# Halving the DMA rows of a weight stream: one load per granule against two half-width loads

## The chip, the cores and the metric

The kernel runs on the 8 cores of one Trainium2 chip. Each core computes its own slice of 32 of the 256 sequence positions; the cores exchange nothing, and every core loads all weights from its own copy in device memory. The metric is the device time of the slowest core, in microseconds (us).

## The reference, cut to what matters

One decoder layer, in float32. All matrices are applied to rows of width 2048:

```python
h = rmsnorm(x, g[0]);  proj = h @ w_in[l]                 # 2048 x 7168
aq, ak, av, fz, iv, qz, gz = jnp.split(proj, split_idx, axis=-1)
attn = dilated_attention(aq, ak, av, rel_bias)            # 8 heads
hg = hgrn2(fz, iv, qz, gz, lb_all[l], hg_norm[l])         # 8 heads
mix = jnp.concatenate([attn, hg], axis=-1) @ w_out[l]     # 2048 x 2048
x = x + rmsnorm(mix, g[1])
hc = rmsnorm(x, g[2]);  mn = rmsnorm(mem, g[3])
cq = hc @ w_cq[l];  ck, cv = jnp.split(mn @ w_ckv[l], 2, axis=-1)
co = softmax(cq ck^T) cv @ w_co[l]                        # 4 heads, 256 memory rows
x = x + rmsnorm(co, g[4])
gate, up = jnp.split(rmsnorm(x, g[5]) @ w_gate_up[l], 2, axis=-1)   # 2048 x 11264
x = x + rmsnorm((jax.nn.silu(gate) * up) @ w_down[l], g[6])         # 5632 x 2048
```

A core has only 32 rows of activations, and some 280 MB of weights pass through it once.

## The kernel before

The weights are cut on the host into 276 **granules**, each a contiguous block in device memory of 128 partitions by 2048 float32 numbers (1 MB, one row of 8 KB for each partition). The 32 granules of `w_gu_last` have only 1536 columns (768 KB, rows of 6 KB). The list `stream` holds them in the order in which TensorE uses them: `w_q` and `w_f` mixed, then `w_k`, `w_gz`, `w_hv`, `w_av`, `w_out`, `w_cq`, `w_ck`, `w_cv`, `w_co`, `w_gu` (64), 16 of `w_down`, `w_gu_last` (32), and 28 of `w_down`.

In SBUF there is a ring of 11 slots, `ring`, of one granule each. The queue of SyncE (SP), lines 271 to 308, walks through the stream. For granule number n of the ring it waits at line 298 until the semaphore `granule_used` says that the granule 11 places earlier has been consumed, and issues one DMA at line 300 into slot n % 11. The DMA adds 16 to `granule_landed[n % 11]` when it is complete (each DMA engine adds one). Three granules, the last of `w_out`, go to a separate buffer `spare` (line 292) and aren't part of the ring. The very last granule is loaded in two parts, of 5/8 and 3/8 of each quarter of its columns, with semaphores of their own (line 304).

TensorE (PE) takes a granule with `granule(g)`: it waits for the landing count of the slot (line 317), multiplies (`project` at line 351, `project_heads` at 358, the forget gates at 426, gate and up at 638, and so on), and its last matmul of the granule adds one to `granule_used`. VectorE, ScalarE and GpSimd do the norms, softmax and copies from PSUM and never touch the ring. Other loads of SP are the two tiles of `x_rows` at the start (8 KB rows), `x_own`, and the two tiles of `mem_rows`.

The order of all this is written out by hand; there is no scheduler between the program and the queues.

Of the kernel before, what the change touches and what calls it, by code (L numbers as in the profile page):

```python
# [56 lines left out]
DMA = 16  # L57
RING = 11
# [44 lines left out]
def trunk(nc, d, beta_dram, out):  # L103
    ctx = ExitStack()
    with ctx:
        def sb(name, shape, dt=F32):
            return ctx.enter_context(nc.sbuf_tensor(name, shape, dt))

        def sem(name):
            return ctx.enter_context(nc.semaphore(name))  # L110


        ring = sb("ring", [P, RING, GRANULE])
# [66 lines left out]
        granule_landed = [sem(f"granule_landed{i}") for i in range(RING)]  # L180
# [90 lines left out]
        @block.sync  # L271
        def _(sp):
            sp.dma_start(consts[:, :], d["consts"]).then_inc(const_landed, DMA)
            sp.dma_start(g_row_x, d["g_x"]).then_inc(g_x_landed, DMA)
            for t in range(KT):
                sp.dma_start(rows[:, t, :], d["x_rows"][t]).then_inc(x_landed[t], DMA)
            for g, source in enumerate(stream):
                if g == G_OUT:
                    sp.dma_start(res[:, :], d["x_own"]).then_inc(own_landed, DMA)
                if g == G_CQ:  # L280

                    sp.wait_ge(rows_summed, 4 * BC)
                    for t in range(KT):
                        sp.dma_start(rows[:, t, :], d["mem_rows"][t]).then_inc(mem_landed[t], DMA)

                    sp.wait_ge(decay_scored, HEAD_GROUPS)
                    sp.dma_start(g_row_mem, d["g_mem"]).then_inc(g_mem_landed, DMA)
                if g == SPARE_AT:

                    sp.wait_ge(decay_scored, HEAD_GROUPS)  # L290
                    for n, later in enumerate(aside):
                        sp.dma_start(spare[:, n, :], stream[later]).then_inc(spare_landed[n], DMA)
                if g in aside:
                    continue
                n = ring_at[g]
                if n >= RING:

                    sp.wait_ge(granule_used, ring_order[n - RING] + 1)
                if g < G_END - 1:
                    sp.dma_start(ring[:, n % RING, 0:source.shape[-1]], source).then_inc(granule_landed[n % RING], DMA)  # L300
                    continue

                for part, landed in zip(LAST_PARTS, last_landed):
                    sp.dma_start(ring[:, n % RING, :].rearrange("p (j n) -> p j n", j=TILES)[:, :, part],
                                 source.rearrange("p (j n) -> p j n", j=TILES)[:, :, part]).then_inc(landed, DMA)
            sp.wait_ge(res_ready, 3)
            sp.dma_start(out[:, OUT_HALVES[0]], res[:, OUT_HALVES[0]]).then_inc(out_stored, DMA)
            sp.wait_ge(out_stored, 2 * DMA)

        @block.tensor  # L310
        def _(pe):
            def granule(g):
                if g in aside:
                    pe.wait_ge(spare_landed[g - aside[0]], DMA)
                    return spare[:, g - aside[0], :]
                n = ring_at[g]
                pe.wait_ge(granule_landed[n % RING], DMA * (n // RING + 1))
                return ring[:, n % RING, :]

            def tile(to, j, n=NB, at=0):  # L320
# [26 lines left out]
            def project(to, operand, g, first, last):  # L347

                w = granule(g)
                for j in range(TILES):  # L350
                    mm = nc.tensor.matmul(tile(to, j), operand, w[:, j * NB:(j + 1) * NB], start=first, stop=last)  # L351
                mm.then_inc(granule_used, 1)

            def project_heads(to, operand, g, first, last):

                w = granule(g)
                for j in range(TILES):
                    mm = nc.tensor.matmul(tile(to, j), operand[:, OWN * j:OWN * (j + 1)], w[:, j * NB:(j + 1) * NB],  # L358
                                          start=first, stop=last)
                mm.then_inc(granule_used, 1)  # L360
# [55 lines left out]
            for h in range(HEADS):  # L416
                for c in range(sum(Q_BY_HEAD[:h]), sum(Q_BY_HEAD[:h + 1])):
                    turn_wait(pe, f"h{c // 2}")
                    project(big[0], h_t[:, c, PAST:SEQ], G_Q[c], c == 0, c == DC - 1)
                w = granule(G_F[h])  # L420
                if h >= 2:
                    pe.wait_ge(fz_exp, h - 1)
                for c in range(DC):
                    if h == 0 and c % 2 == 0:
                        turn_wait(pe, f"h{c // 2}")
                    mm = nc.tensor.matmul(big[1 + h % 2][:, 0:SEQ], w[:, c * P:(c + 1) * P], h_t[:, c, :],  # L426
                                          start=c == 0, stop=c == DC - 1)
                mm.then_inc(granule_used, 1)
                if h < len(GAIN_W):

                    if h == 0:
                        pe.wait_ge(gain_landed, 2 * DMA)
                    else:
                        pe.wait_ge(gain_copied, h)
                    nc.tensor.matmul(low[:, 0:GAIN_W[h]], sel[:, :], gain_in[:, h * NB:h * NB + GAIN_W[h]],
                                     start=True, stop=True).then_inc(gain_spread, 1)
                if h == 6:
                    pe.wait_ge(q_rows_ready, 1)
                    turn("q", [q_rows[:, i * P:(i + 1) * P] for i in range(BC)])

                    pe.wait_ge(bias_landed, HEADS * DMA)
                    pe.wait_ge(mask_landed, DMA)
                    pe.wait_ge(beta_copied, 1)
                    nc.tensor.matmul(mid[:, :], flip, bias_rev[:, :, :].rearrange("p g s -> p (g s)"), start=True, stop=False)
                    spread(mid[:, :], key_mask[:, :], start=False).then_inc(bias_turned, 1)
# [831 lines left out]
```

## Time and profile before

| | us |
|---|---|
| median of 3 runs | 879.07 |
| lowest, highest | 877.5, 888.16 |
| span of the profiled execution, slowest core | 864.5 |
| spans of the other cores | 858.0 to 862.9 |

The profile gives the span from the first to the last instruction of each core. The time of the run has what lies around that span in it; the page gives no time of its own for the profiled execution, so the median is set beside its span: 879.07 - 864.5 = 14.6 us. The span is the number to hold stages of the kernel against, the run's time is the metric. In the page a digit of an engine's line is its busy share in tenths in one of 40 slices of 21.6 us. The line "DMA" is the same for the mean of the core's 16 DMA engines, and "GB/s" is what they moved.

### The profile page before, as it was taken

To read this page: it belongs to the slowest core of one execution; us is meant where nothing else is said; L and a number is where in the kernel's file an instruction comes from. 1 tells how busy PE (TensorE), PEld (TensorE's weight loads), DVE (VectorE), ACT (ScalarE), POOL (GpSimd) and SP (SyncE) were. 2 spreads that over 40 slices of the span, in tenths; PEclk is the share of its full clock that TensorE was granted. 3 is DMA by queue.
4 is the path that set the end of the run, shared out by engine and by line. 5 is a ranking of instruction groups with operands and counts; after the bars stand their busy time and mean duration, and the time that the engine had idled before them with its cause. 6 is when DMAs were issued, how large, how long until landed. Compare 5 with 4: busy or idle time off the path is not lost.

```text
span 864.5 us, 7950 instructions; the slowest of 8 cores (858.0 to 864.5 us)
## 1 busy us (share of the span) xinstructions
PE 604.1 (70%) x3585; PEld 210.0 (24%) x3585; DVE 74.4 (9%) x148; ACT 66.4 (8%) x128; POOL 7.8 (1%) x21
## 2 busy tenths in 40 slices
PE   4999989996666866876555666666656666655665
PEld 2656765883011112621001000000000010000000
DVE  3000561220011100100001000000000000000000
ACT  4100331210030010000001000000000000000000
POOL 1200000000000000000000000000000000000000
PEclk9999999997556586885556555555555555556556
DMA  9999999999999999999999999999999999999994
GB/s 272 337 338 337 324 343 340 341 319 341 344 343 332 343 339 345 334 341 342 341 338 335 341 341 339 335 342 335 343 333 345 341 339 335 338 340 335 345 344 139
DMA packets 42292, 286.92 MB, mean 332 GB/s; under 512 B 4855, under 2 KB 6147, under 8 KB 10638
## 3 DMA queue, kind: packets, MB, share of 16 engines
q1 hardware_dynamic: 41668, 285.94, 97.7%
q8 instruction: 28, 0.46, 0.2%
q0 software_dynamic: 448, 0.36, 0.2%
q10 hardware_dynamic: 144, 0.13, 0.0%
q14 instruction: 4, 0.03, 0.0%
HBM read 286.14 MB, written 0.27 MB: 331 GB/s over the span
## 4 chain that ended last, share of the span: by engine, by line
DMA 75%; PE 22%; DVE 1%; issue 1%; ACT 1%; SPq 0%; DVEq 0%
DMA ring<-in_w_gu 22%; DMA ring<-in_w_down 14%; DMA ring<-in_w_gu_last 9%; DMA ring<-in_w_ck 8%; DMA ring<-in_w_out 7%; PE bank L426 5%; DMA ring<-in_w_cq 4%; DMA ring<-in_w_co 4%; DMA ring<-in_w_f 3%; DMA ring<-in_w_cv 3%; PE bank L367 3%; PE bank L351 3%; PE bank L380 3%; PE bank L638 2%; PE bank L358 2%; PE bank L329 2%
## 5 line engine op out<-in xcount | busy, mean ns | idle before, releaser
L638 PE MATMUL bank<-ring,early 128*32 128x512 f32 (+1 forms) x768 | 166.2, 961 | 100.1 <-DMA ring<-in_w_gu 72.2
L351 PE MATMUL bank<-ring,early 128*32 128x512 f32 x600 | 137.3, 1012 | 78.5 <-DMA ring<-in_w_down 50.2
L638 PEld LDWEIGHTS bank<-ring,early 128*32 128x32 f32 x768 | 19.6, 139 | 243.5 <-DMA ring<-in_w_gu 168.3
L351 PEld LDWEIGHTS bank<-ring,early 128*32 128x32 f32 x600 | 15.5, 138 | 195.0 <-DMA ring<-in_w_down 110.8
L426 PE MATMUL bank<-h_t,ring 128*128 128x256 f32 x256 | 57.4, 382 | 2.9 <-DMA ring<-in_w_f 2.9
L426 PEld LDWEIGHTS bank<-h_t,ring 128*128 128x128 f32 x256 | 48.0, 190 | 15.3 <-DMA ring<-in_w_f 5.5
L380 PE MATMUL bank<-att_t,rows 128*128 128x128 f32 x320 | 37.8, 280 | 0.6 <-DVE att_t L900 0.6
L380 PEld LDWEIGHTS bank<-att_t,rows 128*128 128x128 f32 x320 | 37.1, 196 | 1.8 <-issue 1.0
L351 PE MATMUL bank<-ring,mix_t 128*32 128x512 f32 x104 | 24.2, 1021 | 16.6 <-DMA ring<-in_w_out 16.6
L358 PE MATMUL bank<-ring,early 128*32 128x512 f32 x128 | 22.8, 801 | 17.3 <-DMA ring<-in_w_ck 16.5
L358 PE MATMUL bank<-ring,wide_t 128*32 128x512 f32 x128 | 21.7, 798 | 10.5 <-DMA ring<-in_w_cv 10.5
L367 PE MATMUL bank<-h_t,wide_t 128*128 128x256 f32 x96 | 24.4, 405 | 1.7 <-issue 1.7
L885 ACT ACTIVATE early<-bank 128x512 f32<-128x512 f32 (+1 forms) x3 | 1.7, 562 | 303.0 <-PE bank L638 303.0
L1146 DVE TENSOR_TENSOR early<-bank,early 128x512 f32<-128x512 f32 (+1 forms) x3 | 1.9, 647 | 257.4 <-ACT early L885 257.4
L367 PEld LDWEIGHTS bank<-h_t,wide_t 128*128 128x128 f32 x96 | 18.5, 201 | 8.9 <-issue 6.5
L934 DVE TENSOR_TENSOR early<-bank,gains 128x512 f32<-128x512 f32 x3 | 2.1, 692 | 211.3 <-ACT q_rows L714 211.3
L329 PE MATMUL bank<-consts,rows 128*128 128x128 f32 x64 | 13.6, 375 | 7.8 <-DVE rows L959 7.2
L345 PE MATMUL bank<-early,ones 1*128 1x512 f32 x16 | 15.4, 1105 | 4.0 <-DMA early<-in_g_x 4.0
L351 PE MATMUL bank<-ring,h_t 128*32 128x512 f32 x128 | 15.0, 597 | 0.0
L714 ACT ACTIVATE q_rows<-bank 128x512 f32<-128x512 f32 (+1 forms) x5 | 2.3, 469 | 152.5 <-PE bank L351 78.9
L329 PEld LDWEIGHTS bank<-consts,rows 128*128 128x128 f32 x64 | 10.5, 194 | 13.8 <-issue 13.8
L329 PE MATMUL bank<-consts,wide 128*128 128x128 f32 x48 | 9.4, 344 | 3.1 <-DVE att_t L900 2.3
(142 smaller groups left out, 282.4 us busy)
## 6 DMA issues: line engine op xcount, KB each, us to landing
ring<-in_w_gu SPq DMA_DIRECT2D x64, 1024.0 KB, 32.3
ring<-in_w_down SPq DMA_DIRECT2D x43, 1024.0 KB, 31.6
ring<-in_w_gu_last SPq DMA_DIRECT2D x32, 768.0 KB, 24.7
ring<-in_w_q SPq DMA_DIRECT2D x16, 1024.0 KB, 26.4
ring<-in_w_cq SPq DMA_DIRECT2D x16, 1024.0 KB, 33.8
ring<-in_w_ck SPq DMA_DIRECT2D x16, 1024.0 KB, 32.2
ring<-in_w_cv SPq DMA_DIRECT2D x16, 1024.0 KB, 32.2
ring<-in_w_co SPq DMA_DIRECT2D x16, 1024.0 KB, 31.9
```

The costliest lines, as they stand in the source:

```text
L329: mm = nc.tensor.transpose(turned[at][:, n * P:(n + 1) * P], source, ident)
L345: return nc.tensor.matmul(to, ones[0:1, 0:P], rhs, start=start, stop=stop)
L351: mm = nc.tensor.matmul(tile(to, j), operand, w[:, j * NB:(j + 1) * NB], start=first, stop=last)
L358: mm = nc.tensor.matmul(tile(to, j), operand[:, OWN * j:OWN * (j + 1)], w[:, j * NB:(j + 1) * NB], start=first, stop=last)
L367: mm = nc.tensor.matmul(to[:, 0:SEQ], wide_t[:, c, :], h_t[:, c, :], start=c == 0, stop=c == DC - 1)
L380: mm = nc.tensor.matmul(big[n][:, i * P:(i + 1) * P], rows[:, t, c * P:(c + 1) * P], att_t[:, g % 2, t * P:(t + 1) * P], start=t == 0, sto ...
L426: mm = nc.tensor.matmul(big[1 + h % 2][:, 0:SEQ], w[:, c * P:(c + 1) * P], h_t[:, c, :], start=c == 0, stop=c == DC - 1)
L638: mm = nc.tensor.matmul(tile(to[half], k, width), op_t[:, i, OWN * j:OWN * (j + 1)], w[:, k * width:(k + 1) * width], start=c == 0, stop=c ...
L714: nc.scalar.activation(scratch, source, ACT.Square, accum_out=to_col).then_inc(squared, 1)
L885: nc.scalar.activation(gs[:, 0:width], big[2 * (s % 2)][:, 0:width], ACT.Silu).then_inc(silu_ready, 1)
L934: nc.vector.tensor_tensor(tmp, y, gains[:, k, :], ALU.mult).then_inc(post_scaled, 1)
L1146: nc.vector.tensor_tensor(hid[:, 0:width], big[2 * (s % 2) + 1][:, 0:width], gs[:, 0:width], ALU.mult).then_inc(hid_ready, 1)
```

## The change

Every granule of the ring but the last is loaded by two DMAs, issued one after the other behind the same wait for the slot: the left half of the columns of all 128 partitions, then the right half. Both add to the same semaphore, so TensorE waits for twice the count. A DMA's row, the contiguous piece for one partition, is 4 KB instead of 8 KB (3 KB instead of 6 KB for `w_gu_last`), and in device memory consecutive rows of one DMA lie 8 KB apart, with the other half between them. The three granules of `spare`, the last granule and the activations are loaded as before. Nothing is computed otherwise.

```diff
                 if g < G_END - 1:
-                    sp.dma_start(ring[:, n % RING, 0:source.shape[-1]], source).then_inc(granule_landed[n % RING], DMA)
+                    half = source.shape[-1] // 2
+                    for cols in (slice(0, half), slice(half, 2 * half)):
+                        sp.dma_start(ring[:, n % RING, cols], source[:, cols]).then_inc(granule_landed[n % RING], DMA)
                     continue
...
                 n = ring_at[g]
-                pe.wait_ge(granule_landed[n % RING], DMA * (n // RING + 1))
+                pe.wait_ge(granule_landed[n % RING], 2 * DMA * (n // RING + 1))
                 return ring[:, n % RING, :]
```

On the queue of SP at the start of the kernel, before (the names are the buffer and the input, the shape is that of the DMA):

```order
L276 DMA rows<-in_x_rows 128x2048 x2
L300 DMA ring<-in_w_q 128x2048 x2
L300 DMA ring<-in_w_f 128x2048
L300 DMA ring<-in_w_q 128x2048 x3
L300 DMA ring<-in_w_f 128x2048
L300 DMA ring<-in_w_q 128x2048 x3
L300 DMA ring<-in_w_f 128x2048
L300 DMA ring<-in_w_q 128x2048 [waits granule_used] x3
```

and with the change (its line 302 is the DMA of line 300 before):

```order
L276 DMA rows<-in_x_rows 128x2048 x2
L302 DMA ring<-in_w_q 128x1024 x4
L302 DMA ring<-in_w_f 128x1024 x2
L302 DMA ring<-in_w_q 128x1024 x6
L302 DMA ring<-in_w_f 128x1024 x2
L302 DMA ring<-in_w_q 128x1024 x6
L302 DMA ring<-in_w_f 128x1024 x2
L302 DMA ring<-in_w_q 128x1024 [waits granule_used]
L302 DMA ring<-in_w_q 128x1024
```

The 11 slots are filled by 22 DMAs instead of 11. From then on only the first of a pair waits for its slot.

On the same queue at the end, before:

```order
L300 DMA ring<-in_w_gu_last 128x1536 [waits granule_used] x32
L300 DMA ring<-in_w_down 128x2048 [waits granule_used] x27
L304 DMA ring<-in_w_down 128x4x320 [waits granule_used]
L304 DMA ring<-in_w_down 128x4x192
L307 DMA out<-res 128x256 [waits res_ready]
```

and with the change, where the 27 of `w_down` have become 27 pairs, of which the last two stand here:

```order
L302 DMA ring<-in_w_down 128x1024 [waits granule_used]
L302 DMA ring<-in_w_down 128x1024
L302 DMA ring<-in_w_down 128x1024 [waits granule_used]
L302 DMA ring<-in_w_down 128x1024
L306 DMA ring<-in_w_down 128x4x320 [waits granule_used]
L306 DMA ring<-in_w_down 128x4x192
L309 DMA out<-res 128x256 [waits res_ready]
```

The two parts of the last granule stand where they stood, behind twice the number of DMAs. TensorE's instructions and their waits are the same, in the same order.

## Rows read from the trace of the kernel before

**Rows 1.** Cores: span of each, mean granted TensorE clock; two of eight, and the dies.
```profile
core 4: 858.0 us, clock 0.680
...
core 6: 864.5 us, clock 0.671
...
die 0 (median of its cores): 860.6 us, clock 0.672
die 1 (median of its cores): 861.1 us, clock 0.675
```
**Rows 2.** The page: the chain that ended last, shares of the span by engine.
```profile
DMA 75%; PE 22%; DVE 1%; issue 1%; ACT 1%; SPq 0%; DVEq 0%
```
**Rows 3.** Windows, core 6: from:to, us, engines' busy us, clock, DMA share, GB/s.
```profile
15.00:840.00 825.00, 582.95 (x3507) 205.51 (x3511) 70.38 (x141) 60.31 (x121) 4.97 (x10) 0.67 1.00 339
```
**Rows 4.** The page: DMA packets of all queues.
```profile
DMA packets 42292, 286.92 MB, mean 332 GB/s; under 512 B 4855, under 2 KB 6147, under 8 KB 10638
```
**Rows 5.** Chain of waits in order of time, core 6: start, us, what.
```profile
1.96 11.35 DMA rows<-in_x_rows
...
474.28 32.29 DMA ring<-in_w_gu
506.57 0.04 issue
506.61 1.98 PE bank L638 x8
508.59 0.19 SPq L300
508.78 0.04 issue
508.82 32.04 DMA ring<-in_w_gu
```
**Rows 6.** Windows, core 6: two with 8 KB rows, then one with 6 KB rows.
```profile
50.00:60.00 10.00, 10.00 (x57) 6.38 (x55) 0.00 (x0) 0.98 (x2) 0.00 (x0) 1.00 1.01 349
220.00:230.00 10.00, 5.80 (x24) 0.60 (x24) 0.00 (x0) 0.00 (x0) 0.00 (x0) 0.50 1.00 350
730.00:750.00 20.00, 13.11 (x72) 1.80 (x72) 0.00 (x0) 0.00 (x0) 0.00 (x0) 0.50 1.01 345
```
**Rows 7.** Windows, core 0: 8 KB rows, then 6 KB rows.
```profile
440.00:670.00 230.00, 142.35 (x612) 18.09 (x612) 4.27 (x6) 5.41 (x12) 0.00 (x0) 0.53 1.00 341
680.00:760.00 80.00, 50.35 (x272) 7.26 (x268) 0.69 (x1) 0.00 (x0) 0.00 (x0) 0.54 1.00 337
```
**Rows 8.** The same windows, core 7.
```profile
440.00:670.00 230.00, 139.79 (x600) 17.47 (x596) 4.27 (x6) 5.42 (x12) 0.00 (x0) 0.52 1.00 339
680.00:760.00 80.00, 50.54 (x268) 7.26 (x268) 0.69 (x1) 0.00 (x0) 0.00 (x0) 0.54 1.00 337
```
**Rows 9.** Windows, core 6, while the last granule's short rows pass.
```profile
844.00:848.00 4.00, 2.41 (x12) 0.20 (x8) 0.00 (x0) 0.00 (x0) 0.00 (x0) 0.50 0.93 303
849.00:852.00 3.00, 2.49 (x16) 0.20 (x8) 0.00 (x0) 0.00 (x0) 0.00 (x0) 0.50 0.48 182
```
**Rows 10.** Timeline of SP's queue, core 6: start, us that the issue took, line, what.
```profile
8.02 2.54 SPq L300 DMA_DIRECT2D ring<-in_w_q  x1
10.60 3.09 SPq L300 DMA_DIRECT2D ring<-in_w_q  x1
...
602.49 0.33 SPq L300 DMA_DIRECT2D ring<-in_w_gu  x1
...
831.98 11.12 SPq L304 DMA_DIRECT2D ring<-in_w_down  x1
```
**Rows 11.** Waits of SP's queue, core 6: us in total, times, longest us.
```profile
SPq L300 <- PE bank L358: 81.1, 38, 20.0
```
**Rows 12.** DMA issues: KB each, median us from issue to landing.
```profile
ring<-in_w_gu SPq DMA_DIRECT2D x64, 1024.0 KB, 32.3
...
out<-res SPq DMA_DIRECT2D x1, 128.0 KB, 1.7
```

## The prediction, made before the changed kernel had run

> **What bounds the kernel now.** I began with the cores. They end within 858.0 and 864.5 us and the dies agree at equal clocks [rows 1], so one core, the slowest, stands for all. Then the chain that ended last: DMA is 75% of it and TensorE 22% [rows 2]. A chain share can mean two things, a slow loop of waits or a full pipe, so next I read one turn of it. A load takes 32.29 us from issue to landing, the matmuls of the granule 1.98 us, SP issues the next load into the freed slot within 0.3 us, and that load takes 32.04 us again [rows 5]. Eleven slots turn in 32.29 + 0.04 + 1.98 + 0.19 + 0.04 = 34.5 us, so 3.14 us for a granule. That is what a full pipe also gives: a granule of 1.049 MB at 339 GB/s takes 3.09 us. The windows decide between the two. From 15 to 840 us the DMA engines are busy for a share of 1.00 at 339 GB/s [rows 3]. There is always work queued, and the 32 us are queueing, not latency. So 825 of the 864.5 us are bytes over rate. Only a change of the rate, or a hole in the queue, moves the end. TensorE isn't the bound even at half clock: 1.98 us of matmuls for each granule [rows 5] against 3.09.
>
> What sets the rate? With 8 KB rows single windows reach 349 and 350 GB/s against the mean of 339 [rows 6], and when the flow thins out at the end, busy engines move more: 182 GB/s at a share of 0.48 is 379 at full share, against 303/0.93 = 326 three microseconds earlier [rows 9]. The engines can be faster than 339/16 = 21.2 GB/s each. What holds them back is most likely the memory that they share with other cores. That is a reading, not proof, and a rival below lives on the doubt.
>
> **The sum, part by part.** It is made on the profiled span of 864.5 us plus 14.6 us around it, which is by construction the median, 879.1.
>
> *Bytes.* The same 286.92 MB. Cost 0.
>
> *More DMAs and rows.* Of the 276 granules 3 go to `spare` and the last is untouched, so 272 are split: 240 with 8 KB rows and 32 with 6 KB rows. That adds 272 DMAs and 272 x 128 = 34,816 rows, to 42,292 packets now [rows 4]. The rows are real transfers: packets of 8 KB or more are 42,292 - 10,638 = 31,654, and (240 + 3 spare + 2 of x + 2 of mem) x 128 = 31,616. Each of the 16 engines gets 272 x 8 = 2,176 more rows. What does one more row cost? No row of this trace shows a 4 KB row, so I bound it by three readings:
> - None: 730 to 750 us has 6 KB rows only and moves 345 GB/s, more than the mean of 339 with 8 KB rows [rows 3, 6].
> - 6.8 ns: over whole stages the 8 KB rows of 440 to 670 us go at 341 GB/s on core 0 and 339 on core 7, the 6 KB rows of 680 to 760 us at 337 on both [rows 7, 8]; over all eight cores the means are 339.75 and 337.75. Per engine an 8 KB row then takes 385.8 ns and a 6 KB row 291.1 ns. The difference prices 2 KB at 94.7 ns, and 385.8 - 4 x 94.7 leaves 7 ns that belong to the row. 2,176 x 6.8 ns = 14.8 us.
> - 2.6 ns: the last granule has rows of 1280 and 768 B, 1 KB in the mean. At 844 to 848 us core 6 moves 303 GB/s at a share of 0.93 [rows 9], and the eight cores so corrected have a mean of 322. 1 KB in an engine takes 50.9 ns instead of 48.3 at 339, so 2.6 ns for a row. 2,176 x 2.6 ns = 5.7 us. Some 8 KB rows still pass in that window; if they are half, a short row costs 5 ns.
>
> I take 2.6 ns, +5.7 us: it is the reading with by far the shortest rows, where a price per row must show most, and it lies between the other two. The ends kept for the range are 0 and +14.8 us. A gain isn't excluded; it is a rival.
>
> *The Trainium skill, page "DMA: Bandwidth & Descriptors", section "Rules for kernel authors", speaks against the change: at least 1 MiB for each DMA for full bandwidth; its section "Bandwidth" shows 78% of peak at 1 MB and 32% at 64 KB for DMAs. That is a cost of each DMA taken alone. Rows 5 and 12 show ten loads in flight and a landing time of 32 us for 3.09 us of transfer, so here such a cost would lie under the others; by the rule taken literally the sum would be that of the third rival below.*
>
> *Issues on SP.* An issue that finds room takes 0.33 us [rows 10]. Two take 0.66 us in 3.09 us. Cost 0, hidden under the queued transfers; were the queue empty it would be 0.33 us for each of 272, 90 us.
>
> *The depth of the queue.* Some issues take far longer than 0.33 us. At the start the first to stall is the ninth weight load, 2.54 us from 8.02 us on. The tenth takes 3.09 us from 10.60 us on [rows 10], so it ends at 13.69 us, just after the second x tile, the load issued before all weights, has landed at 1.96 + 11.35 = 13.31 us [rows 5]. At that moment ten weight loads are queued. So the queue holds about ten DMAs of this shape. By bytes or by rows? The second part of the last granule is only 384 KB, but has 4 rows for each partition instead of 1. Its issue takes 11.12 us [rows 10], the time in which 11.12/3.09 = 3.6 ordinary loads leave. At 8 rows and a completion write each these free 32 places, and the part needs 32 + 1. The queue counts rows. So after the change ten half loads fill it: 5 MB, 15.4 us of transfer instead of 31. SP will stand in its issue more and wait for slots less. The engines' work is the same, as the ring still holds 11 granules and a load can be issued whenever a slot is free and the queue has room. The end would only move if the engines ran dry while SP is held. A dry queue needs that no slot comes free for over 15.4 us after the last issue; the longest wait of SP is 20.0 us [rows 11]. Price 0, bounded by 20.0 - 15.4 = 4.6 us. The fast engines also run ahead of the slow ones; that lead shows at the end, where the share falls between 844 and 853 us, about 10 us, which 15.4 us still cover.
>
> *TensorE's wait.* It waits for both halves, and the right half lands when the whole granule did. The last granule stands behind the same bytes. Cost 0.
>
> Sum: 879.1 + 5.7 = 884.8, so **885 us**.
>
> **The rivals.**
>
> *Slower: the gap between two rows is not hidden.* If the pace is each engine's own and not the memory's, every row pays its start in full. The same share of 1.00 at 339 GB/s in every core speaks for it as much as for shared memory; the 379 GB/s of the thinned stretch [rows 9] against it. Its price comes from the stage readings with their rounding against me: 340.25 and 337.25 GB/s give 385.2 and 291.5 ns, so 10.4 ns for a row, 2,176 x 10.4 = 22.6 us: 902 us. It decides from 8.1 ns for a row on, which is 2% of the time.
>
> *Faster: half-width loads read the memory better.* Sixteen engines in smaller, more mixed pieces could come nearer to the best windows. If the whole middle ran at their 349.5 GB/s [rows 6], 825 x (1 - 339/349.5) = 24.8 us would be gained: 854 us. For it speaks only that such windows exist; they come without any change of row size, and 6 KB rows aren't faster over their stage.
>
> *The Trainium skill has a figure on this side: in "DMA: Bandwidth & Descriptors", section "iDMA fabric — 4 AXI ports for 8 engines, asymmetric across TPBs", two cores of a pair load with rows of 4 KiB at about 702 GB/s together, 351 each; an estimate from it is 825 x (1 - 339/351) = 28 us less, 851 us. No row here shows 4 KB rows.*
>
> *Each DMA costs by itself.* The 128 KB store lands 1.7 us after its issue [rows 12], of which 0.4 us is transfer at 339 GB/s. If 1.3 us were paid in line by each added DMA, 272 x 1.3 = 354 us come on top: 1233 us. The share of 1.00 speaks against it.
>
> *The change does nothing*, since the rows are merged or had been cut already. Cut they aren't, by the packet count above; merging two DMAs is nothing the trace hints at. It would give 879 us.
>
> **How the numbers follow.** A difference under 2% (17.6 us) is about what a measurement of this kernel can't tell from no change. My forecast with its bounds of 879 to 894 us has 0.72, no effect at all 0.03, the unhidden gap 0.15 (897 to 910), the faster memory 0.09 (around 854), the cost of each DMA 0.01. Faster by over 2%, below 861.5 us: 0.09. Slower by over 2%, above 896.7 us: 0.16. Within: 0.75. The range from 866 to 904 us leaves out the faster case (0.09), the last one and half of the slow one (0.08): 0.17.
>
> **What would show it.** DMA share stays 1.00 from 15 to 840 us, at 335 to 339 GB/s; 330 or less is the slower rival, 345 or more the faster one. Packets rise to about 42,292 + 34,816 + 272 x 16 = 81,460, with nearly all under 8 KB. A half load lands about 16 us after its issue, not 32, if the queue counts rows; 32 us would refute that reading, though not the time. SP's issues of over 1 us become the rule and its waits for slots fewer. The chain's DMA share stays near 75%. A DMA share under 0.98 in the middle would prove a hole in the queue and the depth argument wrong.

## The result: 2.8% slower, most of it by the rival I had given 0.15

| | us |
|---|---|
| kernel before, median of 4 runs | 878.29 |
| changed kernel, median of 4 runs | 903.18 |
| ratio, 95% interval | 1.0284 [1.0239, 1.0329] |

The forecast was 885 us, with a chance of 0.75 that the time would change by less than 2%. The time came out at 903.18 us, 2.8% slower. That is 1 us inside my range of 866 to 904 us, and it is luck: 885 us with its own bounds ended at 894, and the range reached to 904 only for a part of the rival in which the gap between rows is not hidden. That rival's 902 us is near for a reason that is half luck too, as the experiments show: its row price explains 18 of the 25 us, and a loss that I had given no term makes up most of the rest.

The page of the changed kernel, slices of 22.5 us, on its slowest core:

```profile
span 901.8 us, 8222 instructions; the slowest of 8 cores (894.6 to 901.8 us)
...
DMA  9999999999999999999999999999999999999995
GB/s 259 264 321 311 326 319 278 339 331 323 327 332 323 334 327 331 323 330 334 323 327 330 331 333 333 328 330 327 324 330 318 334 322 325 319 310 323 330 323 181
DMA packets 81462, 286.95 MB, mean 318 GB/s; under 512 B 9207, under 2 KB 10499, under 8 KB 80526
```

The DMA engines are as busy as before, over the same bytes [rows 4], at a lower rate. Two things are to be seen. From the eighth slice to the last but one the rate is 310 to 339 GB/s: a steady loss. And the second and the seventh slice are deep, 264 and 278. The windows of the same core (from:to, us, busy us of the engines, clock, DMA share, GB/s) show both:

```profile
15.00:876.00 861.00, 591.89 (x3503) 208.48 (x3503) 70.26 (x141) 60.02 (x120) 4.96 (x10) 0.66 1.00 324
...
20.00:60.00 40.00, 32.45 (x167) 20.16 (x167) 2.76 (x4) 4.15 (x8) 4.45 (x9) 0.97 0.99 292
...
140.00:160.00 20.00, 17.17 (x275) 12.62 (x274) 4.35 (x8) 1.19 (x2) 0.00 (x0) 1.00 0.94 281
...
440.00:670.00 230.00, 138.19 (x596) 17.48 (x596) 3.58 (x5) 4.82 (x11) 0.00 (x0) 0.53 1.01 330
```

The same two early windows in the kernel before, core 6:

```profile
20.00:60.00 40.00, 39.75 (x218) 24.82 (x216) 2.77 (x4) 5.21 (x11) 4.45 (x9) 1.00 1.00 339
...
140.00:160.00 20.00, 20.00 (x156) 12.21 (x155) 3.25 (x6) 3.30 (x9) 0.00 (x0) 0.94 0.99 339
```

324 GB/s against 339 in the middle of the kernel before [rows 3], 292 against 339 from 20 to 60 us. In 140 to 160 us there is even a hole: a share of 0.94.

One turn of the ring, and the time from issue to landing by the page:

```profile
495.14 18.87 DMA ring<-in_w_gu
514.01 0.04 issue
514.05 1.98 PE bank L640 x8
516.03 1.79 SPq L302
```

```profile
ring<-in_w_gu SPq DMA_DIRECT2D x128, 512.0 KB, 16.7
```

A half load lands 16.7 us after its issue, not 32.3 [rows 12], and between two loads the chain now passes through SP's issue, 1.79 us that it stands waiting for room in the queue, where it was 0.19 us [rows 5]. The page's chain gives "SPq" 12% of the span instead of 0%. That looks like a new bottleneck and is none, as e1 and e4 show.

### The profile page after: what moved, and what is told of

Its sections match the earlier page's. It is cut to its first block, busy times and chain, and to the rows that moved or that the text cites. A ratio compares the mean times of both kernels' runs of the same rounds, so it can differ in the third digit from the quotient of the medians.

```text
span 901.8 us, 8222 instructions; the slowest of 8 cores (894.6 to 901.8 us)
## 1 busy us (share of the span) xinstructions
PE 613.5 (68%) x3585; PEld 213.1 (24%) x3585; DVE 74.3 (8%) x148; ACT 66.4 (7%) x128; POOL 7.8 (1%) x21
## 2 busy tenths in 40 slices
DMA packets 81462, 286.95 MB, mean 318 GB/s; under 512 B 9207, under 2 KB 10499, under 8 KB 80526
## 4 chain that ended last, share of the span: by engine, by line
DMA 66%; PE 19%; SPq 12%; issue 1%; DVE 1%; ACT 0%; DVEq 0%
DMA ring<-in_w_gu 17%; DMA ring<-in_w_down 15%; SPq L302 12%; DMA ring<-in_w_gu_last 7%; DMA ring<-in_w_out 4%; DMA ring<-in_w_co 4%; DMA ring<-in_w_ck 4%; DMA ring<-in_w_cq 4%; PE bank L428 3%; PE bank L382 3%; PE bank L353 3%; DMA ring<-in_w_q 3%; DMA ring<-in_w_av 2%; PE bank L640 2%; DMA ring<-in_w_f 2%; DMA ring<-in_w_cv 2%
## 5 line engine op out<-in xcount | busy, mean ns | idle before, releaser
L353 PE MATMUL bank<-ring,early 128*32 128x512 f32 x600 | 139.1, 1025 | 86.9 <-DMA ring<-in_w_down 57.2
L428 PE MATMUL bank<-h_t,ring 128*128 128x256 f32 x256 | 62.0, 404 | 8.5 <-DMA ring<-in_w_f 8.5
L428 PEld LDWEIGHTS bank<-h_t,ring 128*128 128x128 f32 x256 | 51.2, 203 | 22.5 <-DMA ring<-in_w_f 12.1
L360 PE MATMUL bank<-ring,early 128*32 128x512 f32 x128 | 25.4, 883 | 16.1 <-DMA ring<-in_w_ck 15.3
L347 PE MATMUL bank<-early,ones 1*128 1x512 f32 x16 | 15.4, 1103 | 4.4 <-DMA early<-in_g_x 4.4
## 6 DMA issues: line engine op xcount, KB each, us to landing
ring<-in_w_gu SPq DMA_DIRECT2D x128, 512.0 KB, 16.7
ring<-in_w_cv SPq DMA_DIRECT2D x32, 512.0 KB, 15.5
```

The lines of the kernel that those rows point to most:

```text
L347: return nc.tensor.matmul(to, ones[0:1, 0:P], rhs, start=start, stop=stop)
```

## The experiments

The theories, lettered as in the expectations: **R**, a price of each row; **D**, a price of each DMA; **A**, the holes between the rows in device memory; **Q**, a queue too shallow in bytes; and, for one core alone, **E** (the price belongs to the engine) against **M** (to the competition for the memory). The runs were made on three chips, the result above on the first. The kernel before takes 870.29 us on the second (e1 to e4) and 863.55 or 863.57 us on the third (e5 to e8, e9 to e12), so ratios are compared, and rates within one chip. The kernel before has no profile on these two chips; e4 on the second and e7 and e10 on the third, all with 8 KB rows and no change of time, stand in for it.

**e1: one DMA, rows of 4 KB.**

```diff
+                    width = 2 * (source.shape[-1] - GAP)
+                    sp.dma_start(ring[:, n % RING, 0:width].rearrange("p (h n) -> p h n", h=2),
+                                 source[:, :, 0:width // 2]).then_inc(granule_landed[n % RING], DMA)
...
+        shared[name] = tight(np.pad(halves, [(0, 0)] * (halves.ndim - 1) + [(0, GAP)]))
```

> One DMA for a granule, as before, but with rows of 4 KB: the host leaves a gap of 256 B between the left and the right half of each row in device memory, so the 8 KB piece can't be moved as one; the addresses are else read in the order of the kernel before. (The three granules of spare get 4 KB rows too, and the last granule four DMAs instead of two.) So rows double, DMAs don't, and the queue, which counts rows, holds about 5 granules, as in the changed kernel. Theory R (each row has a price that the engines can't hide, 11 ns for each of 2176 rows of an engine): 903 us, 2.8% over the kernel before. Theory D (each DMA has a price, 0.09 us for each of 272): no change. Theory A (reading halves with the other half left out in between is slow in the memory): no change. Theory Q (the queue is too shallow in bytes): 903 us, as R.

Measured 892.09 us (four runs, 886.29 to 897.19), ratio 1.0239 [1.0132, 1.0345]. Rows double, DMAs don't, and most of the loss is there. D falls as the main cause, and A too. SP's issues ("SPq") are only 1% of this kernel's chain, where the changed kernel has 12%, and the loss is there all the same:

```profile
DMA 70%; PE 24%; DVE 2%; SPq 1%; ACT 1%; issue 1%; DVEq 0%
```

**e2: the change, halves apart in device memory.**

```diff
-                        sp.dma_start(ring[:, n % RING, cols], source[:, cols]).then_inc(granule_landed[n % RING], DMA)
+                        sp.dma_start(ring[:, n % RING, cols], apart[h]).then_inc(granule_landed[n % RING], DMA)
```

> The changed kernel, with the weights laid out by the host so that all left halves of a granule stand first (512 KB without a hole) and then all right halves. Two DMAs, 4 KB rows, each DMA reads contiguous memory. Theory A (address pattern): the loss goes away, 879 us. Theories R, D and Q: 903 us as the changed kernel, 2.8% over the kernel before.

Measured 891.28 us, ratio 1.021 [1.0126, 1.0294]. The windows of e1 and of e2 from 440 to 670 us:

```profile
440.00:670.00 230.00, 138.64 (x596) 17.34 (x588) 4.26 (x6) 5.42 (x12) 0.00 (x0) 0.53 1.00 331
```

```profile
440.00:670.00 230.00, 135.81 (x588) 17.11 (x588) 4.27 (x6) 5.41 (x12) 0.00 (x0) 0.54 1.01 331
```

One DMA or two: 331 GB/s, with nearly gapless reads in both. What they share is the row of 4 KB, and a queue that holds less than before: a load lands after 23.1 us in e1 and 18.3 us in e2. Both are clearly slower than the kernel before, but their intervals leave open whether by over 2%.

**e3: two DMAs with 8 KB rows, split at partition 64.**

```diff
-                    half = source.shape[-1] // 2
-                    for cols in (slice(0, half), slice(half, 2 * half)):
-                        sp.dma_start(ring[:, n % RING, cols], source[:, cols]).then_inc(granule_landed[n % RING], DMA)
+                    for part in (slice(0, P // 2), slice(P // 2, P)):
+                        sp.dma_start(ring[part, n % RING, 0:source.shape[-1]],
+                                     source[part, :]).then_inc(granule_landed[n % RING], DMA)
```

> Two DMAs for a granule, one for partitions 0 to 63 and one for 64 to 127, each with 64 rows of 8 KB. DMAs double, rows stay, and the queue holds 9 granules if it has some 90 places and each engine gets 4 rows and a completion for a DMA. Theory D: 903 us. Theories R, A and Q: 879 us. Another engine mapping of the rows is a risk: if the two DMAs load the ports unevenly it could be slower for that reason.

Measured 1224.96 us (four runs, 1182.70 to 1254.28), far above every number expected; uneven ports had been named as a risk, without a number. Two windows of core 0, the slowest:

```profile
60.00:120.00 60.00, 42.75 (x192) 25.94 (x190) 0.69 (x1) 3.59 (x8) 0.00 (x0) 0.86 1.02 224
420.00:480.00 60.00, 42.83 (x234) 22.76 (x234) 5.91 (x11) 5.34 (x10) 0.00 (x0) 0.76 1.02 353
```

All 16 engines count as busy and move 224 GB/s, two thirds of the usual. From 20 to 120 us all eight cores are at 223 to 235 GB/s. Later they differ: core 0 moves 353 for a while, core 7 does 344 in stretches where core 0 has 225, and from 680 to 760 us core 5 moves 382 while core 4 moves 242. The run says nothing on D, and showed that the way to split is a matter by itself. That is why e7 was made.

**e4: before, with five granules in flight.**

```diff
+                if n >= IN_FLIGHT:
+                    sp.wait_ge(granule_landed[(n - IN_FLIGHT) % RING], DMA * ((n - IN_FLIGHT) // RING + 1))
```

> The kernel before with one more wait: SP issues a load only when the load five places earlier has landed, so at most five granules are in flight, the depth in bytes that the changed kernel's queue has. Rows, DMAs and addresses as before. Theory Q: 903 us, and the holes of the first 160 us show. Theories R, D and A: 879 us, with a time to landing of 15.5 us instead of 32.

Measured 868.12 us, ratio 0.997 [0.9927, 1.0012]; the landing time, and the middle:

```profile
ring<-in_w_gu SPq DMA_DIRECT2D x64, 1024.0 KB, 15.5
```

```profile
440.00:670.00 230.00, 141.04 (x604) 17.65 (x604) 4.27 (x6) 5.41 (x12) 0.00 (x0) 0.52 1.00 339
```

Half the depth costs nothing, and 339 GB/s stand. Q falls. With e1, in which SP's issues are 1% of the chain at the same 331 GB/s, the reading of the chain falls too: SP stands in its issue because the queue is full, and that is not what the time is lost by.

**e5 and e6: the change and the halves apart, side by side.**

> The change once more, unaltered, timed on the same chip as the next three. So far it was 2.8% over the kernel before on one chip, and one DMA with 4 KB rows was 2.4%, two DMAs with the halves apart 2.1% on another. Theory R alone (only the number of rows matters): 1.021 to 1.024, as those two. Theory R + A (the holes between the rows in device memory add their own loss, in the first 160 us, where the changed kernel moved 292 GB/s from 20 to 60 us and the other two 322): 1.028, clear of the next run.

> Two DMAs, 4 KB rows, halves apart in device memory, once more beside the change. R alone: the same as the change. R + A: 0.5 to 0.8% under the change, 1.021, with no hole from 20 to 60 us.

Measured 889.94 us, 1.0315 [1.0294, 1.0337], for the change, and 882.87 us, 1.0258 [1.022, 1.0296], for the halves apart. The edit of the second is that of e2. The intervals touch, and two of the six runs of the halves apart (889.05 and 890.13 us) lie among the four of the change. But the medians are 7 us apart, 5 us by the ratios, the difference goes the same way as between the two other chips, and the profile shows where it lies. First the change, its slowest core 6, then the halves apart, its slowest core 7:

```profile
20.00:60.00 40.00, 34.43 (x173) 21.42 (x172) 2.26 (x4) 4.15 (x8) 4.44 (x9) 0.91 0.99 299
60.00:120.00 60.00, 54.41 (x252) 37.65 (x252) 11.77 (x29) 9.54 (x17) 0.00 (x0) 0.94 0.99 328
120.00:160.00 40.00, 32.35 (x410) 24.05 (x409) 16.20 (x40) 8.25 (x12) 0.00 (x0) 0.89 0.94 281
...
440.00:670.00 230.00, 135.71 (x592) 17.09 (x588) 3.58 (x5) 4.82 (x11) 0.00 (x0) 0.54 1.01 333
```

```profile
20.00:60.00 40.00, 39.71 (x212) 24.95 (x210) 2.77 (x4) 5.72 (x11) 4.44 (x9) 1.00 1.00 326
60.00:120.00 60.00, 54.05 (x323) 37.75 (x320) 18.77 (x45) 12.87 (x21) 0.00 (x0) 1.00 1.00 335
120.00:160.00 40.00, 38.04 (x462) 29.14 (x461) 12.45 (x30) 7.46 (x16) 0.00 (x0) 1.00 0.99 328
...
440.00:670.00 230.00, 138.46 (x596) 16.91 (x596) 4.27 (x6) 5.43 (x12) 0.00 (x0) 0.54 0.99 333
```

In the middle both move 333 GB/s. From 20 to 60 us the change moves 299 against 326 (its eight cores 295 to 324, those of the other 323 to 327). TensorE gets 34.4 us of work done there instead of 39.7. It is missing later: from 120 to 160 us TensorE is late, no slot comes free, and the DMA share sinks to 0.94 and the rate to 281. SP's longest wait for a slot in this stretch of the change:

```profile
SPq L302 <- PE bank L458: 12.4, 1, 12.4
```

With the halves apart the same wait is 8.9 us. In bytes the three windows are short by 40 x 27, 60 x 7 and 40 x 47 GB/s x us, together 3.4 MB, 10 us at 333 GB/s; the spans of these two cores are 890.1 and 881.3 us. So R + A: the layout has its own loss, only at the start. Even apart, 4 KB rows lose more there than in the middle, 323 to 327 GB/s against 337 to 342 in e7 and e10. Why left and right halves are read more slowly at the start is open; no run tries it.

**e7: two DMAs with 8 KB rows, even and odd partitions.**

```diff
+                    for first in range(2):
+                        sp.dma_start(ring[first::2, n % RING, 0:source.shape[-1]],
+                                     source[first::2, :]).then_inc(granule_landed[n % RING], DMA)
```

> Two DMAs with 8 KB rows for a granule, one for the even and one for the odd partitions, so that each DMA reaches all of the buffer's partitions from 0 to 127 and not one half of them. The split at partition 64 ran at 225 GB/s. Theory P (there all 16 engines wrote to the 64 partitions of one DMA at a time, and half of the write ports carried it): the rate is back at 339 GB/s and the time within 1% of the kernel before, which also says that 272 more DMAs cost under 9 us. Theory D' (DMAs of 64 rows are slow by themselves, for the queue or the engines): over 1100 us again.

Measured 864.6 us, ratio 1.0033 [0.9996, 1.0069], and 340 GB/s from 440 to 670 us. So 272 more DMAs cost at most 0.7%, 6 us, and by the medians 1 us: D is out. A DMA of 64 rows isn't slow either; one to a single half of the partitions is, as P said. (e3 also differs from e7 in that each of its DMAs reads 512 KB without a hole; e2 reads so too, at 331 GB/s.) By the Trainium skill, page "DMA: Bandwidth & Descriptors", section "The descriptor swizzle", the writes to partitions 0 to 63 go to 8 of 16 ports. An estimate from the 435 GB/s for all 16 in the section "Where 436 GB/s comes from" of the same page of the Trainium skill is 218 GB/s for half. The 224 GB/s of e3 agree; its stretches at 353 and 382, in which the two halves may have overlapped, aren't explained.

**e9: rows of 2 KB.**

```diff
+                    piece = source.shape[-1] - GAP
+                    sp.dma_start(ring[:, n % RING, 0:PIECES * piece].rearrange("p (h n) -> p h n", h=PIECES),
+                                 source[:, :, 0:piece]).then_inc(granule_landed[n % RING], DMA)
```

> One DMA for a granule with rows of 2 KB, a gap of 256 B after each in device memory (1.5 KB rows in w_gu_last; the last granule as before, the spare granules in 2 KB rows too). Against 8 KB rows an engine has three more rows for each 8 KB. Linear in rows at 9.4 ns: 8 KB take 386.6 + 28.2 = 414.8 ns, 316 GB/s in the middle, about 930 us on a chip where the kernel before takes 870. If only a threshold between 8 and 4 KB matters: 331 GB/s as with 4 KB rows, 892 us. If the price per row is hidden less and less as rows shrink: under 310 GB/s, over 945 us.

Measured 917.3 us, ratio 1.062 [1.0581, 1.0658], where linear rows gave 930 us for a kernel before of 870, so 1.069. A threshold between 8 and 4 KB (892 us, 331 GB/s) and a price that grows as rows shrink (over 945 us, under 310 GB/s) both fall:

```profile
440.00:670.00 230.00, 132.98 (x572) 16.53 (x572) 3.58 (x5) 4.82 (x11) 0.00 (x0) 0.54 1.01 318
```

**e8: rows of 16 KB, and e10: its control.** Pairs of granules in one DMA, `ring[:, n % RING:n % RING + 2, :]` from weights laid out in pairs; the control only sets `RING = 10` and `SPARE = 2`.

> The other way: from w_cq on, 170 granules (all but w_gu_last and the last two) are loaded in pairs, one DMA of 2 MB with rows of 16 KB into two neighbouring slots, from weights that the host laid out so. For that the ring has 10 slots and spare 2. Theory R, linear in rows at 9.4 ns (339 against 331 GB/s in the middle of the kernels with 8 and 4 KB rows): 680 rows fewer for each engine, 6.4 us or 0.7% faster, 342 to 344 GB/s from 440 to 670 us. Theory S (the rate at 8 KB rows is already what the shared memory gives, and a row's price shows only below that): 339 GB/s, no change.

> The kernel before with 10 slots in the ring and 2 spare granules, the control for the 16 KB rows. Five loads in flight were enough, so the smaller ring should cost nothing in the middle; at most a few us in the first 200 us, where TensorE is late. 0 to 0.5% slower.

Measured 861.37 us, 0.9979 [0.9963, 0.9996], for 16 KB, and 864.04 us, 0.9995 [0.9979, 1.001], for the control. The middle of the first, then of the second:

```profile
440.00:670.00 230.00, 128.48 (x608) 23.61 (x604) 4.27 (x6) 5.41 (x12) 0.00 (x0) 0.60 1.00 344
```

```profile
440.00:670.00 230.00, 142.42 (x612) 17.81 (x612) 4.27 (x6) 5.41 (x12) 0.00 (x0) 0.53 1.00 340
```

The rate rises as R said. The time gains 0.2% (0.3% against the control), not 0.7%: in this run seven cores have spans of 852.2 to 858.0 us, but the slowest 862.5, and the metric is the slowest.

All four row sizes are now on one chip. Mean rate of the eight cores from 440 to 670 us (for 8 KB the mean of e7, 339.8, and e10, 340.6), and what 8 KB then take one engine. All 16 engines move 16 x 8,192 = 131,072 B in that time, so it is 131,072 B over the rate:

| row | GB/s | ns for 8 KB | per row more |
|---|---|---|---|
| 16 KB (e8) | 343.4 | 381.7 | |
| 8 KB (e7, e10) | 340.2 | 385.3 | 3.6 / 0.5 = 7 |
| 4 KB (e5, e6) | 333.1 | 393.5 | 8.2 / 1 = 8 |
| 2 KB (e9) | 319.1 | 410.8 | 17.3 / 2 = 9 |

Nearly a line through all: 7 to 9 ns for each row.

**e11 and e12: one core alone, before and changed.**

> The kernel before on one core alone (the last slice of the sequence; the other seven cores compute nothing, so seven eighths of the output are missing). If the memory shared between cores sets the 339 GB/s of the kernel before, the rate rises where TensorE isn't late, to 379 GB/s and over, the share-corrected rate of the thinned stretch at the end. If each engine's own pace sets it, 339 GB/s stays.

> The changed kernel on one core alone, likewise. If a row's price belongs to each engine (theory E), it is paid here too: 9 to 14 ns for each added row, so the rate stands 2.5 to 4% under that of the one-core kernel before. If the price comes only from the competition in the shared memory (theory M), the two one-core kernels have the same rate.

One run of each: 715.56 and 734.64 us, 2.7% apart. The start and the middle, first before, then changed:

```profile
20.00:60.00 40.00, 39.75 (x216) 25.08 (x215) 2.08 (x3) 4.54 (x9) 4.46 (x9) 1.00 1.01 411
440.00:670.00 230.00, 148.27 (x811) 19.32 (x803) 2.63 (x4) 4.06 (x6) 0.00 (x0) 0.71 1.01 420
```

```profile
20.00:60.00 40.00, 39.64 (x215) 24.85 (x214) 2.11 (x4) 5.14 (x10) 4.46 (x9) 1.00 1.03 402
440.00:670.00 230.00, 138.67 (x787) 18.94 (x787) 2.63 (x4) 4.06 (x6) 0.00 (x0) 0.76 1.03 407
```

Both halves of the question are answered, by one run each. Alone, the engines move 420 GB/s instead of 340: what the other cores do at the same time does set the rate of the kernel before. And alone, 8 KB take 312.1 ns in one row and 322.0 in two: 10 ns for a row, with no other core at all. So M falls, and the price is paid in full under competition too. That it belongs to the engine (E), and not to another part of the core's own path to the memory, fits but isn't separated by these runs.

The start tells something more. From 20 to 60 us one core alone moves 411 and 402 GB/s, 319 and 326 ns for 8 KB: 7 ns for a row, and no more. The extra loss of the interleaved halves, which the eight cores had in this stretch, doesn't show with one core.

By the Trainium skill, page "HBM Reference", section "Specifications (TRN2)", a core alone reads well above its share, about 425 GB/s, and about 358 with its neighbour; 420 and 340 here. The Trainium skill's page "DMA: Bandwidth & Descriptors", section "Why small descriptors are slow (HBM only)", has some 3 cycles of overhead for each packet. With the 850 MHz of its section "Where 436 GB/s comes from", and one packet for a row, an estimate is 3.5 ns and 8 us for the change. The rule points the right way; the 7 to 10 ns measured decide.

## Why the prediction was right and where it was wrong

- **What bounds the kernel**: right. Bytes over rate, a DMA share of 1.00, and e11 shows that the other cores hold the rate at 340 instead of 420 GB/s, as the reading of a shared memory had it.
- **The price of a row**: the step that failed, a term mis-sized by a factor of 3. I took 2.6 ns (+5.7 us); measured are 8.2 ns between 8 and 4 KB, 2,176 x 8.2 = 17.8 us, against the 19.3 us (by the ratio 22.3) that e6 costs. I had chosen the reading with the shortest rows. But I had divided its 303 GB/s by the share of 0.93 [rows 9]. Uncorrected, 1 KB in 54.1 ns against 48.3 gives 5.8 ns, and the window still held long rows. Dividing took for granted that the idle engines left the others' rate as it was. That is probably what was wrong, as my own 379 GB/s beside it said that fewer engines go faster each; no run tests it. The reading over whole stages [rows 7, 8] rests on 80 and 230 us and eight cores, and was the one to take. It was 6.4 ns, 14.0 us, and not 6.8: the eight 6 KB rates have a mean of 337.9, not 337.75. The reading of zero was one window of 20 us against a mean.
- **The idea behind the small price**: that a gap in an engine hides under a bound elsewhere. My slower rival had the same idea: it let a row cost its full price only if the pace were each engine's own. Its price came true and its condition didn't. The other cores set the pace (e11), and a row still costs 8 ns (e5, e6), against 10 ns with no other core (e12). A busy share of 1.00 did not mean that there was slack in the engines for the gaps to hide in.
- **Address order**: missed. I priced rows and DMAs, and gave a cost of the pattern in device memory no term. It is 5 to 7 us of the 26 us that the change costs on the third chip (e5 against e6). With the 17.8 us of the rows that gives 23 to 25 us.
- **Depth of the queue**: its price of 0 was right (e4). The reading that the queue counts rows held for the half loads, 16.7 us against 16 foretold. As a strict count it fails: e1 has twice the rows in one DMA and lands in 23.1 us, not 15.5, and e9 with four times the rows in 17.4.
- **Cost of each DMA, SP's issues, TensorE's wait**: right at 0, within 0.7% (e7, and e1 against e2).
- **No hole in the middle**: wrong. The share falls to 0.94 from 140 to 160 us, when SP waits 12.0 us for a slot. I had called 15.4 us safe. The kernel before waits 14.4 us there without a hole, and e4 with five granules in flight and e6 with the same half loads (a wait of 8.9 us) have none either. So neither the depth nor the half loads make it alone: it came with TensorE, which a slow start had made late. Why 12.0 us were enough isn't shown.
- **The signs**: the packets rose to 81,462, as foretold, and SP waits for slots less (210 us in all instead of 509) and stands in its issue more. The rate of 335 to 339 GB/s and the chain's DMA share near 75% were wrong: 324 GB/s and 66%, with 12% for SP's issues.
- **The time around the span**: wrong. All four runs of the changed kernel lie 1.7 to 1.8 us over the span of their slowest core. So the 14.6 us that I put between 864.5 and 879.07 were no such time; the profile of before was of a faster execution than the timed ones. Rates of before and after across those two profiles (339 and 324) overstate the loss for the same reason, and no cost above is worked out from them.
- **The chances**: the unhidden gap, with its 10.4 ns and 902 us, was nearest. 0.15 was too little for it: two of my three readings missed low, and the only stage-long one was nearer to it. That its 902 us came within 1 us of the time is luck in part, as its 22.6 us for rows stand for some 18 of rows and 5 to 7 of address order.
- **The faster rival**: no run with smaller rows was faster. The 351 GB/s for a core with rows of 4 KB, from which its 851 us came, weren't reached: 333 GB/s here (e5, e6).

## What to carry to other kernels

In a stream that keeps all DMA engines busy, count the contiguous rows of one engine and add some 8 ns for each (7 to 9 measured with eight cores, for rows from 16 down to 2 KB). This came on top of the limit of the rate in both cases seen here, 340 GB/s with eight cores and 420 with one. Rows of 8 KB or more are worth keeping (4 KB cost 2.1 to 2.6% here, 2 KB 6.2%; 16 KB gained 0.2%), while twice the DMAs (at most 0.7%) and a queue of 16 us instead of 32 cost nothing that these runs show. Where loads must be split, split so that each part still reaches all partitions, and lay the weights out so that each part is contiguous in memory.

## What the runs showed of the hardware that I had not expected

- Loads to partitions 0 to 63 and to 64 to 127 in turn ran at 223 to 235 GB/s from 20 to 120 us with all engines busy, later at up to 382 on some cores, and took the kernel from 870.29 to 1224.96 us; even and odd partitions ran at 340.
- A row's price is about the same with eight cores (7 to 9 ns) and with one (7 to 10 ns), though the rate is 340 GB/s with eight and 420 with one.
- Interleaved halves in device memory were slow at the start only, 295 to 324 GB/s from 20 to 60 us against 323 to 327, and equal at 333 from 440 us on. With one core alone the loss at the start wasn't there.
- The depth of SP's queue: about five granules of half loads with 8 rows for each engine (16.7 us to land), but some seven where a DMA has 16 (23.1 us).
